# Halo parts of the values in pairs, up-projection turns between gates, and two smaller reorderings

### Which function is being tuned?

```python
h = dilated_attention(x, w_in, w_out)            # (window, dilation): (128,1), (512,4), (2048,16)
x = layer_norm(ALPHA * x + h, ln_g[0], ln_b[0])
gate, val = split(x @ w_up)
conv = conv_b + sum(conv_w[t] * gate_padded[:, t:t + S] for t in range(3))
f = (silu(conv) * val) @ w_down
x = layer_norm(ALPHA * x + f, ln_g[1], ln_b[1])
```

### What was edited?

Five things. (1) `weigh_local` does all its own-row products and then all its halo-row products, where it alternated, and `halo_values` runs for two chunks at once after every second `own_values` (chunks 6 and 7 after the first turn of the outputs); y has three buffers (`k % 3` for `k % 2` wherever it is read or written), the third over a tile whose last reader is done by then. Slots of even value chunks are thereby released one chunk later. (2) All halo heads of the output projection come ahead of x1's transposes, where the last head came behind them; the halo's first statistics product moves into the middle of `value_up(0)`, and `value_up` is no longer cut in halves. (3) `turn_up` comes alone after each `gate_up`, where two came together after two `down`. (4) ACT's and DVE's lists in the feed-forward follow that order. (5) DVE rotates the second half of the first strided keys ahead of that step's queries.

```diff
             with ExitStack() as raw:
                 vloc_back = sb("vloc_back", [P, D], F32, raw)
             y_odd = at("y_odd", [P, 2, H, J, RES])
-            vloc_rows = at("vloc_rows", [P, D])
-            y = (y_even, y_odd)
+            with ExitStack() as raw:
+                vloc_rows = sb("vloc_rows", [P, D], F32, raw)
+            y_third = at("y_third", [P, 2, H, J, RES])
+            y = (y_even, y_odd, y_third)
         with ExitStack() as feed:
             def ft(name, shape, dt=F32):
                 return sb(name, shape, dt, feed)
...
 
                 pe.wait_ge(masked, STEPS)
                 pe.wait_ge(p_stored12, PAIRS)
-                for v, pt in ((vloc_back[:, :], pt_back), (vloc_rows[0:ROWS, :], pt_rows)):
+                by_window = ((vloc_back[:, :], pt_back), (vloc_rows[0:ROWS, :], pt_rows))
+                for v, pt in by_window:
                     begins = pt is pt_back
                     for h in range(H):
                         mm(own_out(h), own_rows(pt[:, h, :, :]), v[:, h * E:(h + 1) * E], start=begins and h % 4 < 2, stop=False,
                            skip_group_check=True)
+                for v, pt in by_window:
+                    begins = pt is pt_back
                     for h in range(H):
                         mm(halo_out(h), halo_rows(pt[:, h, :, :]), v[:, h * E:(h + 1) * E], start=begins and h < 4, stop=False,
                            skip_group_check=True)
...
                 weigh_inputs(k + 1)
                 arrived(AT["v", k])
                 own_values(k, range(H))
-                halo_values(k)
+                if k % 2 == 1:
+                    halo_values(k - 1)
+                    halo_values(k)
 
             def turn_own(half):
                 if half == 0:
...
             for half in range(2):
                 own_values(KT - 1, range(4 * half, 4 * half + 4)).then_inc(o_ready, 1)
             turn_own(0)
+            halo_values(KT - 2)
             halo_values(KT - 1)
             turn_own(1)
 
...
 
             pe.wait_ge(norm_loaded, 16)
             met_rows(MET_BANK, square(N_MEAN2), small[:, 12:14], ln_stats).then_inc(met, 1)
-            halo_projection(range(3, H - 1))
+            halo_projection(range(3, H)).then_inc(att_ready, 1)
             for part in range(2):
                 pe.wait_ge(ln_done, part + 1)
                 for j in range(2):
                     c = part * CW + j * P
                     last = nc.tensor.transpose(bank[:, XT_BANK + part, j * P:(j + 1) * P], x1[:, c:c + P], ident[:, :])
                 last.then_inc(x1_turned, 1)
-            halo_projection([H - 1]).then_inc(att_ready, 1)
 
             def gate_up(c):
                 n = AT["gate", c]
...
                     last = mm(o, x1h[:, k, :], low[:, k, :], start=False, stop=k == KT - 1)
                 last.then_inc(gate_ready, 1)
 
-            def value_up(c, halves=range(2)):
+            def value_up(c):
                 n = AT["value", c]
-                if halves[0] == 0:
-                    arrived(n)
-                    if c >= 2:
-                        pe.wait_ge(value_stored, c - 1)
+                arrived(n)
+                if c >= 2:
+                    pe.wait_ge(value_stored, c - 1)
                 w = cols(slot(n))
-                for k in (k for half in halves for k in ((0, 1, 4, 5), (2, 3, 6, 7))[half]):
+                for k in (0, 1, 4, 5, 2, 3, 6, 7):
                     if c == 0 and k in (0, 2):
                         pe.wait_ge(x1_own, k // 2 + 1)
+                    if c == 0 and k == 2:
+
+                        met_rows(MET_HALO_BANK, square(N_MEAN4), small[:, 22:24], lnh_stats).then_inc(met_halo, 1)
                     for f in range(2):
                         last = mm(bank[f * OWN:(f + 1) * OWN, VALUE_BANK + c % 2, 0:P], x1own[:, k, :], w[:, k, f * P:(f + 1) * P],
                                   start=k == 0, stop=k == KT - 1)
-                if halves[-1] == 1:
-                    last.then_inc(value_ready, 1)
+                last.then_inc(value_ready, 1)
 
             def turn_up(c):
                 pe.wait_ge(gate_stored, c + 1)
...
                     last.then_inc(f_ready, 1)
 
             value_up(0)
-            met_rows(MET_HALO_BANK, square(N_MEAN4), small[:, 22:24], lnh_stats).then_inc(met_halo, 1)
-            value_up(1, [0])
             pe.wait_ge(varh_ready, 1)
             mm(bank[:, MET_HALO_BANK, 3:4], square(N_MEAN4), small[:, 24:25], start=True, stop=True).then_inc(met_halo, 1)
-            value_up(1, [1])
-            value_up(2, [0])
+            value_up(1)
             pe.wait_ge(lnh_done, 1)
             for j in range(2):
                 last = nc.tensor.transpose(bank[:, XT_HALO_BANK, j * P:(j + 1) * P], x1_halo[:, j * P:(j + 1) * P], ident[:, :])
             last.then_inc(x1_halo_turned, 1)
-            value_up(2, [1])
+            value_up(2)
             gate_up(0)
             gate_up(1)
             turn_up(0)
             gate_up(2)
+            turn_up(1)
             value_up(3)
             down(0)
-            turn_up(1)
-            turn_up(2)
             for a in range(3, UPS, 2):
                 if a > 3:
                     value_up(a)
                 value_up(a + 1)
                 gate_up(a)
+                turn_up(a - 1)
                 gate_up(a + 1)
+                turn_up(a)
+                down(a - LAG)
                 if a + 1 < UPS - 1:
-                    down(a - LAG)
                     down(a + 1 - LAG)
-                    turn_up(a)
-                    turn_up(a + 1)
-            turn_up(UPS - 2)
-            down(UPS - 4)
             turn_up(UPS - 1)
             down(UPS - 3)
             down(UPS - 2)
...
 
             for k in range(KT):
                 sc.wait_ge(y_ready, k + 1)
-                if k >= 2:
-                    sc.wait_ge(v_done, k - 1)
+                if k >= 3:
+                    sc.wait_ge(v_done, k - 2)
                 for r in range(2):
                     src = bank[:, Y_BANK + r, 0:2 * H * J].rearrange("p (g h j) -> p g h j", g=2, h=H)
-                    last = act_(y[k % 2][:, :, :, :, r], src, ACT.Copy)
+                    last = act_(y[k % 3][:, :, :, :, r], src, ACT.Copy)
                 last.then_inc(y_stored_act, 1)
             sc.wait_ge(o_ready, 1)
             act_(orow[:, 0:CW], bank[:, OWN_BANK, 0:CW], ACT.Copy).then_inc(o_stored_act, 1)
...
             gate(0)
             store_gate(2)
             high(gate0 + 2 + SPLITS)
+            gate(1)
             for a in range(3, UPS, 2):
-                gate(a - 2)
                 store_value(a)
+                store_gate(a)
                 store_value(a + 1)
+                if a + SPLITS < UPS:
+                    high(gate0 + a + SPLITS)
                 gate(a - 1)
-                for c in (a, a + 1):
-                    store_gate(c)
-                    if c + SPLITS < UPS:
-                        high(gate0 + c + SPLITS)
-            gate(UPS - 2)
+                store_gate(a + 1)
+                if a + 1 + SPLITS < UPS:
+                    high(gate0 + a + 1 + SPLITS)
+                gate(a)
             gate(UPS - 1)
             sc.wait_ge(final_ready, 1)
             sc.dma_start(out[:, S:], z[OWN:, :]).then_inc(stored, 16)
...
             mask(LOCALS - 1)
             rope_k(LOCALS, 0)
             low(split_ahead(LOCALS) + 1)
+            rope_k(LOCALS, 1)
             rope_q(LOCALS)
             for i in range(LOCALS + 1, STEPS):
-                rope_k(i - 1, 1)
+                if i > LOCALS + 1:
+                    rope_k(i - 1, 1)
                 if i in MERGE_AT:
                     merge_groups(MERGE_AT[i])
                 low(split_ahead(i) + 1)
...
                 v = bank[:, FT_BANK + c % 2, 2 * ROWS:2 * ROWS + P].rearrange("p (f n) -> p f n", f=2)
                 tt(hid[:, c % HIDS, :, :], cv[:, c % 2, :, :], v, ALU.mult).then_inc(hidden_ready, 1)
 
-            for c in range(UPS):
-                if c >= 1:
-                    taps(c - 1)
-                if c + SPLITS < UPS:
-                    low_half(gate0 + c + SPLITS, 0)
-                if c == UPS - 1:
-                    taps(c, [0])
-                if c >= 1:
-                    hidden(c - 1)
-                if c + SPLITS < UPS:
-                    low_half(gate0 + c + SPLITS, 1)
-            taps(UPS - 1, [1, 2])
+            low(gate0 + SPLITS)
+            for c in range(2):
+                taps(c)
+                low_half(gate0 + c + 1 + SPLITS, 0)
+                hidden(c)
+                low_half(gate0 + c + 1 + SPLITS, 1)
+            for a in range(3, UPS, 2):
+                taps(a - 1)
+                if a + SPLITS < UPS:
+                    low_half(gate0 + a + SPLITS, 0)
+                hidden(a - 1)
+                taps(a)
+                if a + SPLITS < UPS:
+                    low_half(gate0 + a + SPLITS, 1)
+                hidden(a)
```

(13 more changed lines are left out.)

### What does the profiler show before the change?

One profiled execution on the slowest core, in us unless ns is written; L12 is line 12 of the kernel. 1 busy time (PEld: TensorE's weight loads), 2 busy tenths in 40 slices (PEclk: granted clock), 3 DMA queues, 4 the chain that ended last, 5 costly groups with the idle time before them and its releaser, 6 DMA issues.

```text
span 330.1 us, 6484 instructions; the slowest of 8 cores (327.8 to 330.1 us)
## 1 busy us (share of the span) xinstructions
PE 317.0 (96%) x2733; PEld 264.2 (80%) x2733; DVE 200.7 (61%) x356; ACT 117.6 (36%) x226; POOL 89.8 (27%) x55
## 2 busy tenths in 40 slices
PE   3999999999999999999999999999999999999991
PEld 3989977887888878887889988888658986876940
DVE  0234638699795997699679752222446866663344
ACT  1103436551516331561235542222710835333110
POOL 0011352949826385629364000000010000000001
PEclk9999999999999999999999999999999999999998
DMA  7999999999956153343615999999999999999001
GB/s 169 313 331 336 343 324 355 334 321 342 341 196 248 38 216 125 131 138 119 196 61 183 339 321 341 338 342 343 336 350 294 329 339 325 338 343 339 7 2 32
DMA packets 13292, 84.32 MB, mean 255 GB/s; under 512 B 1616, under 2 KB 2384, under 8 KB 4048
## 3 DMA queue, kind: packets, MB, share of 16 engines
q1 hardware_dynamic: 13184, 83.78, 75.5%
q10 hardware_dynamic: 80, 0.13, 0.1%
HBM read 83.64 MB, written 0.26 MB: 254 GB/s over the span
## 4 chain that ended last, share of the span: by engine, by line
PE 72%; issue 23%; DMA 2%; DVE 1%; POOL 0%; SPq 0%; POOLq 0%; DVEq 0%
PE bank L587 9%; PE bank L588 9%; PE bank L589 9%; PE bank L743 5%; PE bank L569 3%; PE bank L604 3%; PE bank L613 3%; PE bank L614 3%; PE bank L615 2%; PE bank L751 2%; PE bank L684 2%; PE bank L685 2%; PE bank L686 2%; PE bank L827 2%; PE bank L541 2%
## 5 line engine op out<-in xcount | busy, mean ns | idle before, releaser
L1196 DVE TENSOR_TENSOR ring_low<-ring,wh 128x1024 fp32r<-128x1024 f32 x36 | 59.9, 1692 | 18.3 <-ACT wh L1007 18.2
L1007 ACT ACTIVATE wh<-ring 128x1024 fp32r<-128x1024 f32 x54 | 54.0, 1048 | 11.7 <-DMA ring<-in_w 9.9
L1498 POOL TENSOR_TENSOR ring_low<-ring,wh 128x1024 fp32r<-128x1024 f32 x18 | 50.4, 2820 | 8.7 <-ACT wh L1007 8.7
L587 PE MATMUL bank<-inputs,wh 128*128 128x512 f32 x128 | 51.6, 403 | 0.1
L588 PE MATMUL bank<-inputs,wh 128*128 128x512 f32 x128 | 50.6, 396 | 0.0
L589 PE MATMUL bank<-inputs,ring_low 128*128 128x512 f32 x128 | 50.5, 395 | 0.0
L1512 POOL TENSOR_TENSOR krot<-krot 128x512 f32<-128x512 f32 x16 | 25.8, 1613 | 39.7 <-DVE krot L1226 39.7
L1030 ACT ACTIVATE p<-p,stats 128x128 f32<-128x128 f32 (+1 forms) x24 | 9.9, 414 | 58.3 <-DVE stats L1259 58.3
L587 PEld LDWEIGHTS bank<-inputs,wh 128*128 128x128 f32 x128 | 24.0, 188 | 6.1 <-issue 1.0
L589 PEld LDWEIGHTS bank<-inputs,ring_low 128*128 128x128 f32 x128 | 24.1, 188 | 5.9
L588 PEld LDWEIGHTS bank<-inputs,wh 128*128 128x128 f32 x128 | 24.1, 188 | 5.1
(11 more groups left out here) (185 smaller groups left out, 632.9 us busy)
## 6 DMA issues: line engine op xcount, KB each, us to landing
ring<-in_w SPq DMA_DIRECT2D x53, 1024.0 KB, 16.7
later<-in_w SPq DMA_DIRECT2D x17, 1024.0 KB, 16.5
xnat<-in_xnat SPq DMA_DIRECT2D x1, 2048.0 KB, 29.2
norms<-in_norms SPq DMA_DIRECT2D x1, 1793.0 KB, 10.9
xrest<-in_xt SPq DMA_DIRECT2D x2, 632.0 KB, 24.1
ring<-in_first SPq DMA_DIRECT2D x4, 256.0 KB, 6.1
ring<-in_w SPq DMA_DIRECT2D x2, 512.0 KB, 9.5
later<-in_w SPq DMA_DIRECT2D x2, 512.0 KB, 26.0
```

Source lines behind the costliest of these rows:

```text
L587: mm(o, high[:, k, cs], inputs[:, :, 0, k, :], start=k == 0, stop=False)
L1007: act_(wh[m % SPLITS][:, hs], slot(n)[:, hs], ACT.Copy).then_inc(high_ready, 1)
L1196: tt(slot_low(n)[:, hs], slot(n)[:, hs], wh[m % SPLITS][:, hs].bitcast(F32), ALU.subtract).then_inc(low_dve, 1)
L1498: add(slot_low(n)[:, hs], slot(n)[:, hs], wh[m % SPLITS][:, hs].bitcast(F32), ALU.subtract).then_inc(low_pool, 1)
```

### How long did it take before?

| | before |
|---|---|
| time, median of 3 | 332.05 us |
| the profiled execution: its own time / its span on the slowest core | 332.25 us / 330.1 us |
| granted TensorE clock of the cores | 0.992 to 0.997 |
| PE busy | 317.0 us (96%) |
| DVE / ACT / POOL busy | 200.7 / 117.6 / 89.8 us |
| PE's waits that the trace names | 5.1 us for the first DMA, 1.2 us for the last LayerNorm's statistics, 0.4 us for x1, 0.3 us issue |
| DMA from 181 us to 305 us | 294 to 350 GB/s in each slice |
| weight chunks of 1 MB, issue to landing | median 16.7 us |

### What did the forecast say?

The prediction took TensorE to bound the kernel, busy 317.0 of 330.1 us. Halo products 0.6, Norm 0.25 and turns 0.4 us sum to 1.25 us, about 330.8 us, set at 330.7 us as switches may be worth more; range 329.8 to 331.8 us.

### What happened to the run time?

New time over old: 0.9923, so faster.

The changed kernel takes 329.4 us (329.24 to 329.56) against 332.02 us: ratio 0.9923, 95% interval 0.9906 to 0.994.

The account below looks back on a forecast made before the run.

Parts of the forecast that it names:

- the price of the moved turns: Feed-forward: eight turns at 0.31 us each in pairs cost 0.24 us between gates; up to 0.56 us, counted as 0.4 us.
- the wait ahead of the first strided scores: Strided stage: the first keys' rotation moves earlier on DVE, no wait of PE hangs on it; gain put at nothing.
- The doubt that a turn ahead of a down would keep its price: Feed-forward: the turn ahead of a down may keep more of its price, so 0.4 us was counted, not 0.56 us.
- Halo products: Value stages: eight halo groups become four, 0.4 us; local values lose one own and one halo group, 0.2 us; together 0.6 us.
- Norm: Ahead of x1's transposes: last halo head fills the 0.37 us wait but no longer covers ACT's x1 copy; 0.25 us counted.
- The risks: Feed-forward: later release of value slots, or hidden's place behind ACT's high part, makes PE wait; slower by over 0.2%, chance 0.08.
- The way to be slower: Feed-forward: PE waits once per pair of steps, some 0.5 us five times, ending at 333.3 us; slower by over 0.2%, chance 0.08.

### Why was the prediction right in its direction and wrong in its size?

The forecast was 330.7 us, with 329.8 to 331.8 us as its range; the kernel takes 329.4 us against 332.0 us. The direction was right, and so was the general mechanism: no product is saved, PE loses time where one kind of products follows another, and the change makes it do so less often. Two steps failed: the price of the moved turns, and the wait ahead of the first strided scores that was put at nothing.

**The main cause** of the gain is that TensorE changes less often between three kinds of products, told apart by their stationary columns: 4 (halo rows, whose outputs lie in slots of 32 partitions), 64 (own rows, and the values and downs of the feed-forward, in slots of 64) and full width (gates with 68, transposes with 68 or 128, the weighing of the inputs with 128). Each change costs about 0.12 to 0.15 us. The feed-forward loses eight of them and 1.18 us (0.15 each), the local values two and 0.26 us (0.13 each), the values of the inputs five and 0.59 us (0.12 each). Were halo and own rows one kind, these two value stages would have lost no change at all, so the step between 64 and 4 columns counts as well. With only the turns (the small transposes behind the gates) put back to their old places the kernel took 330.7 us, so they are worth 1.3 of the 2.6 us. A round of the feed-forward is two chunks of gates, values, turns and downs. With the turns in pairs, but between gates, it took 13.32 us, as with single ones (13.34); with single turns put between downs it took 13.91 us, and 13.61 us in the kernel before: 2, 2, 6 and 4 changes. The runs show the price and what it goes by. That what is lost is a drain of the array fits, but no run separates a drain from any other cost of the same change. The Trainium skill, page "TensorEngine Tiling (Array Packing)", section "Key Properties", has changes of tiling mode drain TensorE, and the count of changes in this case agrees.

**The step that failed most: the price of a moved turn, 0.4 us for all, measured 1.18 us.** The forecast took a turn's cost as the time from its start to the start of the next group, 0.31 us in a pair and 0.24 us between gates, and then counted 0.4 of the 0.56 us that eight turns make by this, out of caution. But what a group costs is also paid by its neighbours: the downs ahead of the pair took 3.59 us and take 3.48 us without a turn behind them, the values behind it 3.64 us and now 3.59 us. Gates, downs, turns and values of a round together were 13.61 us and are 13.34 us, 0.27 us in place of the 0.14 us by the turns' own starts. The doubt that a turn ahead of a down would keep its price was wrong the other way: it stands at a change that is there anyway and adds none. Two gates with both turns take 6.26 us and two gates alone 5.76 us, 0.25 us a turn, as forecast for the cheap place.

**The step that was missed outright: no wait of PE was said to hang on the earlier rotation of the first strided keys.** The rotation's new place gives 0.32 us, and the forecast put it at nothing. The profile listed a wait of 0.3 us ahead of the scores without a releaser, as "issue", and the forecast left it out. It was a real wait on another engine: the rotation of the keys stood behind that of the queries on DVE, so POOL's sum of the rotated keys ended at 75.78 us and the scores began at 75.88 us. With this one move made alone the stage from the first strided keys to the first weighing of the inputs fell from 140.39 to 140.07 us.

**Halo products: 0.6 us forecast, 0.86 us measured** (0.26 + 0.59, rounded). The mechanism was right. The forecast counted six changes less at 0.10 us, the excess that a halo group itself shows; seven went, at 0.12 us. In the local values the own groups became shorter too (by 0.15 us together, the halo groups by 0.12 us), and chunks 6 and 7 came to have their own products in one run, a further change less that was not counted.

**Norm, the last halo head moved ahead of x1's transposes: 0.25 us forecast, 0.32 us measured.** The wait of 0.37 us was filled and 0.17 us came back as a wait for ACT's copy, about as forecast; one change of kind less, at the 0.12 us measured elsewhere, would make up the rest; no run made this move alone.

**The risks did not come.** Slots of even value chunks come free later, yet with the halo part alone PE waited for no load behind it and the feed-forward was as long as before (56.93 us). ACT's and DVE's new lists brought no wait of PE either. The way to be slower, 0.5 us more in each round, rested on no row, and none of it was seen.

### What carries over to other kernels?

- Where TensorE never waits, list its work by stationary width and count the changes between 64-column, narrower (here 4 in slots of 32) and full-width products in one round; order groups so that small full-width work (transposes, statistics) stands beside full-width products, alone or in a pair. A change was worth 0.12 to 0.15 us here.
- Price a moved group by the length of the whole round with and without it, not by the group's own start to start: half of the saving lay in its neighbours.
- A gap that a profile marks with no releaser, in front of an instruction that waits on several semaphores, may be another engine: look at what ended just before it.

### What did the runs show of the hardware beyond that?

POOL's sum of 128x512 rotated keys took 2.32 us while DVE's split of two SBUF tiles ran beside it, and 1.30 us beside DVE's rotation of the queries, whose first three instructions have one input in PSUM; the split took 1.73 us a half (3.45 us for two). The fourth instruction of that rotation adds two SBUF tiles and overlapped the end of POOL's sum and the start of POOL's next split: it took 0.65 us, and 0.41 us in the kernel before, with POOL idle. So the place of a POOL sum against DVE's list can change its length by 1 us. The Trainium skill, "GPSIMD Engine Reference", section "Specifications", has the two engines share their SBUF interfaces, with contention from DVE instructions with two SBUF inputs; these rows agree.
